# A transformer of three blocks: the slots of weights on both sides of each stage border run token block by token block, with four split and four raw weight buffers

## The edit

Three slots before each border and three behind it are run for token block 0 and then for token block 1. `t_half` is half of a `t_slot`, with the same matmuls. `f_half` is an `f_slot` for 128 tokens: each matmul has half the columns, and all of the weights are loaded once for each block. Normalization, transposes and `take` are done for each block by itself, and so is the end, whose output is stored in four parts. The sums of the down slots lie in banks 0 to 3 and begin with their own first matmul. Four slots are held split (each block needs three of them at once) and four raw buffers remain; the two buffers of the `w_ada` loads stand next to them. The feed-forward order runs gate and up of turns 0 and 1 first and the last three down slots at the end. The convolution's products rotate over four pairs of banks; `w_ada` steps are spread anew over the stages. At the border into the attention the first four slots have tokens on the partitions and use `t_half`. The core of the diff, cut:

```diff
-NRAW, NHL, NADA = 6, 3, 2
+NRAW, NHL, NADA = 4, 4, 2
...
+    places = itertools.cycle((0, 2, 3, 1))
...
+    def ffn(n, w_gate, w_up, w_down, places):
+        order = [("gate", 0), ("up", 0), ("gate", 1), ("up", 1), ("down", 0)]
+        for turn in range(2, TURNS - 2):
             order += [("gate", turn), ("up", turn), ("down", turn - 1)]
-        order.append(("down", TURNS - 1))
+        order += [(kind, turn) for turn in (TURNS - 2, TURNS - 1) for kind in ("gate", "up")]
+        order += [("down", turn) for turn in range(TURNS - 3, TURNS)]
         for kind, turn in order:
             source = t_source(w_down, turn * COLS) if kind == "down" else f_source(w_gate if kind == "gate" else w_up, turn * COLS)
...
+    def f_half(name, bank, xs, tb, blocks=2, stage=None):
+
         s = at[name]
-        h = s % NHL
+        h, tok = s % NHL, slice(tb * P, tb * P + P)
         pe.wait_ge(sig("w_lo"), s + 1)
+        for b in range(blocks):
+            out = ps[:, bank + b, :].rearrange("p (a n) -> p a n", a=2)
+            for k in range(KB):
+                w = slice(k * COLS + b * P, k * COLS + b * P + P)
+                if stage is not None and b == 0 and k % 2 == 0:
+                    pe.wait_ge(sig("take_lo"), 4 * (2 * stage + tb) + k // 2 + 1)
+                if k:
+                    pe.matmul(out[:, 0, tok], lo[:, h, w], xs[:, k, 0, tok], start=False, stop=False)
+                last = pe.matmul(out[:, :, tok], hi[:, h, w], xs[:, k, :, tok], start=(k == 0), stop=(k == KB - 1))
+                if not k:
+                    pe.matmul(out[:, 0, tok], lo[:, h, w], xs[:, k, 0, tok], start=False, stop=False)
...
+    def turn(stage, source, tb):
+        for first in range(2):
+            for p in (first, first + 2):
+                for k in range(2):
+                    feature = (2 * p + k) * P
+                    tr = pe.transpose(c.turned_pair(stage, tb, p, k), source[:, feature:feature + P], c.ident[:, :])
+            tr.then_inc(sig("turned"), 1)
...
+    def first_slots(names, banks, xs, stage, ready, value, source):
+
+        f_half(names[0], banks[0], xs, 0, 2, stage)
+        f_half(names[1], banks[1], xs, 0)
+        pe.wait_ge(sig(ready), value)
+        turn(stage, source, 1)
+        f_half(names[2], banks[2], xs, 0)
+        f_half(names[0], banks[0], xs, 1, 2, stage)
+        f_half(names[1], banks[1], xs, 1)
+        f_half(names[2], banks[2], xs, 1)
+
...
-    def open_sums():
-        for n in range(4):
-            pe.matmul(ps[:, 4 + n, :], c.zeros16[:, :], c.zeros16[:, 0:1].to_broadcast([P, 512]), start=True, stop=False, skip_group_check=True)
...
+    def feed_forward(n):
+
+        up(n, 1)
+        pe.wait_ge(sig("gate_sum"), n * TURNS + 2)
+        down(n, 0)
+        for turn_ in range(2, TURNS - 2):
+            gate(n, turn_)
+            up(n, turn_)
             down(n, turn_ - 1)
+        for turn_ in (TURNS - 2, TURNS - 1):
+            gate(n, turn_)
+            up(n, turn_)
 
...
-    t_slot("w_out768", 0, xs_b, 6, False, False)
+    t_half("w_out768", 0, xs_b, 6, 0, False, False)
...
-    t_slot("w_out256", 0, xs_b, 2, False, True)
-
-    for tb in range(NT):
-        pe.wait_ge(sig(f"scr{tb}"), 2)
-        turn(c.scr, 4, tb)
-    feed_forward(0, None, 0)
-
...
+    t_half("w_out256", 0, xs_b, 2, 0, False, True)
+    t_half("w_out768", 0, xs_b, 6, 1, False, False)
+    t_half("w_out0", 0, xs_b, 0, 1, False, False)
+    pe.wait_ge(sig("normed"), 3)
+    turn(FFN0, c.scr[0], 0)
+    t_half("w_out256", 0, xs_b, 2, 1, False, True)
+
+    first_slots(("gate0.0", "up0.0", "gate0.1"), (4, 6, 0), c.x_of[0], FFN0, "normed", 4, c.scr[1])
+    feed_forward(0)
+    down_half(0, TURNS - 3, 0)
+    down_half(0, TURNS - 2, 0)
+    pe.wait_ge(sig("gate_sum"), TURNS)
+    ada_finish(0, 4)
+    down_half(0, TURNS - 1, 0)
+    down_half(0, TURNS - 3, 1)
+    down_half(0, TURNS - 2, 1)
+    pe.wait_ge(sig("x_added"), 3)
+    turn(CONV, c.x_res[:, 0, :], 0)
+    down_half(0, TURNS - 1, 1)
+
...
+    t_half("conv_out3", 0, xs_b, 6, 0, False, True)
+    t_half("conv_out1", 0, xs_b, 2, 1, False, False)
+    t_half("conv_out2", 0, xs_b, 4, 1, False, False)
+    pe.wait_ge(sig("normed"), 5)
+    turn(FFN1, c.scr[0], 0)
+    t_half("conv_out3", 0, xs_b, 6, 1, False, True)
...
+    def take(stage, tb):
+
+        dst, tok = xs[TAKE_TO[stage]], slice(tb * P, tb * P + P)
+
+        def scaled(p):
+            for k in range(2):
+                scale, shift = c.modulation(stage, 2 * p + k)
+                src = c.turned_pair(stage, tb, p, k)
+                if shift is None:
+                    made = dve.tensor_scalar(c.pairs[:, p, k, :], src, scale, None, ALU.mult)
+                else:
+                    made = dve.tensor_scalar(c.pairs[:, p, k, :], src, scale, shift, ALU.mult, ALU.add)
+            made.then_inc(sig("take_tmp"), 1)
+
+        def low_part(p):
+            dve.wait_ge(sig("take_hi"), 4 * (2 * stage + tb) + p + 1)
+            dve.tensor_tensor(dst[:, 2 * p:2 * p + 2, 1, tok], c.pairs[:, p, :, :], dst[:, 2 * p:2 * p + 2, 0, tok].bitcast(F32),
                               ALU.subtract).then_inc(sig("take_lo"), 1)
 
-        for j in range(KB // 2):
-            use = ("take_lo", 4 * stage + j + 1)
-            if j % 2 == 0:
-                h = HALF_OF[use]
-                for k in (2 * j, 2 * j + 1):
-                    scale, shift = c.modulation(stage, k)
-                    dve.wait_ge(sig("turned"), 4 * TURN_OF[stage] + j + 1)
...
+    def ln_sum(stage, tb, held, name):
+
+        total, minus_mean, sq, r, shift = c.norm_pieces(tb)
+        if tb == 0:
+            dve.wait_ge(sig("block0_done"), held)
+        else:
+            dve.wait_ge(sig("w_used"), at[name] + 1)
+        step(dve.tensor_tensor(c.scr[tb], c.tokens_out(0)[tb], c.row_gain[1], ALU.mult))
+        step(dve.scalar_tensor_tensor(c.scr[tb], c.x_res[:, tb, :], DEEPNORM_ALPHA, c.scr[tb], ALU.mult, ALU.add, accum_out=total))
+        dve.tensor_scalar(minus_mean, total, -1.0 / (32 * D), None, ALU.mult).then_inc(sig("ln_mean"), 1)
+
+    def ln_scale(stage, tb, rstd):
+        total, minus_mean, sq, r, shift = c.norm_pieces(tb)
+        dve.wait_ge(sig("rstd"), rstd)
+        dve.wait_ge(sig("ln_mean"), 2 * stage + tb + 1)
+        step(dve.scalar_tensor_tensor(shift, minus_mean, 32.0, r, ALU.mult, ALU.mult))
+        dve.tensor_scalar(c.scr[tb], c.scr[tb], r, shift, ALU.mult, ALU.add).then_inc(sig("normed"), 1)
 
...
+    add_rms(0, 3, c.row_gain[2])
+    pre_norm(0, 4)
+    low(at["up0.0"])
+    take(FFN0, 0)
+    add_rms(1, 5, c.row_gain[2])
+    low(at["gate0.1"])
+    pre_norm(1, 6)
+    take(FFN0, 1)
+    feed_forward(0)
+
...
+        for side in range(2):
+            part = slice(side * 512, side * 512 + 512)
+            dve.scalar_tensor_tensor(c.x_res[:, tb, part], c.x_res[:, tb, part], r, c.row_gain[2][:, part],
+                                     ALU.mult, ALU.add).then_inc(sig("out_ok"), 1)
```

More of the change, by code:

```diff
@@ L1 @@
+import itertools
 import math
@@ L49, in half_uses @@
 def half_uses():
[L51 to L64, removed]
+    takes = lambda stage: [("take", stage, tb) for tb in range(NT)]
+    sums = lambda names: [("f_sum", name) for name in names]
+    uses = takes(MIX) + sums(SUMS[:9]) + takes(FFN0) + takes(CONV) + sums(SUMS[9:21]) + takes(FFN1)
+    uses += takes(FOXKV) + takes(FOXQ) + sums(SUMS[21:]) + takes(FFN2)
+    last, half_of, free_by, side = {}, {}, {}, 0
+    for use in uses:
+        if use[0] == "take":
+            halves, signal = (0, 1), ("take_lo", 4 * (2 * use[1] + use[2]) + 4)
+        else:
+            halves, signal = (side,), ("f_sum", SUM[use[1]])
+            half_of[use[1]], side = side, 1 - side
+        free_by[use] = sorted({last[h] for h in halves if h in last})
+        for h in halves:
+            last[h] = signal
     for stage, ffn in ((CONV, 1), (FOXKV, 2)):
-        for j in range(2):
-            free_by[("take_lo", 4 * stage + j + 1)] = ("up_sum", TURNS * ffn)
-    return {use: (n + 1) % 2 for use, n in number.items()}, free_by
+        free_by[("take", stage, 0)] = [("up_sum", TURNS * ffn)]
+    return half_of, free_by
 HALF_OF, HALF_FREE = half_uses()
@@ L148, in weight_slots @@
     fox += [(f"fo{n}", t_source(t["attn_w_o_2"][0], n * 2 * P)) for n in range(4)]
-    for n, (name, source) in enumerate(fox):
-        slots.append((name, source, (n + 1) % 3))
-    ffn(2, t["ffn_w_gate_2"][1], t["ffn_w_up_2"][1], t["ffn_w_down_2"][1], 3)
+    places = itertools.cycle((1, 0))
+    for name, source in fox:
+        slots.append((name, source, next(places)))
+    ffn(2, t["ffn_w_gate_2"][1], t["ffn_w_up_2"][1], t["ffn_w_down_2"][1], itertools.cycle((0, 2, 3, 1)))
     return slots
@@ L158, in source, with ada_places @@
         return w[part * 2 * P:(part + 1) * 2 * P, :].rearrange("(k p) n -> p k n", p=P)[:, :, col:col + D]
[L160 to L166, removed]
+    chunks = [(t["w_ada_2"][0], n * D) for n in range(6)]
```

(215 more changed lines are left out.)

833 lines of the change are left out of this document (381 added, 452 removed).

## The computation

```python
def first_block(x, pre_mix_norm, post_mix_norm, pre_ffn_norm, post_ffn_norm, w_in, w_out,
              lru_conv_w, lru_conv_b, lru_wa, lru_ba, lru_wx, lru_bx, lru_lambda,
              gla_gate_w2, gla_gate_b, gla_norm, rel_bias, w_ffn_gate, w_ffn_up, w_ffn_down):
    for l in range(DEPTH):
        h = rms_norm(x, pre_mix_norm[l])
        mix = hybrid_mixer(h, w_in[l], lru_conv_w[l], lru_conv_b[l], lru_wa[l], lru_ba[l],
                           lru_wx[l], lru_bx[l], lru_lambda[l], gla_gate_w2[l], gla_gate_b[l],
                           gla_norm[l], rel_bias)
        x = x + rms_norm(mix @ w_out[l], post_mix_norm[l])
        h = rms_norm(x, pre_ffn_norm[l])
        f = (jax.nn.silu(h @ w_ffn_gate[l]) * (h @ w_ffn_up[l])) @ w_ffn_down[l]
        x = x + rms_norm(f, post_ffn_norm[l])
    return x


def short_conv_mixer(h, w_in, conv_w, w_out):
    """y = W_out( B * conv_w3( C * V ) ), with [B | C | V] = h @ W_in (single combined projection).
    conv_w (CONV_WIDTH, D) is depthwise and causal (left-padded)."""
    d = h.shape[-1]
    gb, gc, v = jnp.split(h @ w_in, 3, axis=-1)
    u = gc * v
    conv = lax.conv_general_dilated(
        u, conv_w[:, None, :].astype(u.dtype),
        window_strides=(1,), padding=[(CONV_WIDTH - 1, 0)],
        dimension_numbers=("NWC", "WIO", "NWC"), feature_group_count=d)
    return (gb * conv) @ w_out

def shared_kv(x, c, w_ada_kv, b_ada_kv, w_k, w_v, w_f, b_f):
    """K, V and cumulative log forget gates, computed once from the stream after the last A layer."""

def second_block(x, c, w_ada, b_ada, conv_w_in, conv_w, conv_w_out, w_ada_kv, b_ada_kv,
              w_k, w_v, w_f, b_f, attn_w_q, attn_w_o, ffn_w_gate, ffn_w_up, ffn_w_down,
              ln1_g, ln1_b, ln2_g, ln2_b):
    c_act = jax.nn.silu(c)
    k = v = log_fcum = None
    for l in range(DEPTH_2):
        sh1, sc1, g1, sh2, sc2, g2 = jnp.split(c_act @ w_ada[l] + b_ada[l], N_MOD, axis=-1)
        h = modulate(x, sh1, sc1)
        if l < N_A:
            y = short_conv_mixer(h, conv_w_in[l], conv_w[l], conv_w_out[l])
        else:
            if l == N_A:
                k, v, log_fcum = shared_kv(x, c, w_ada_kv, b_ada_kv, w_k, w_v, w_f, b_f)
            j = l - N_A
            y = forgetting_attention(h, attn_w_q[j], k, v, log_fcum, attn_w_o[j])
        x = layer_norm(DEEPNORM_ALPHA * x + g1[:, None, :] * y, ln1_g[l], ln1_b[l])
        h = modulate(x, sh2, sc2)
        y = swiglu(h, ffn_w_gate[l], ffn_w_up[l], ffn_w_down[l])
        x = layer_norm(DEEPNORM_ALPHA * x + g2[:, None, :] * y, ln2_g[l], ln2_b[l])
    return x


def setup_inputs(seed=0):
    out = dict(first_inputs(seed))
```

## The kernel as it stood

| | |
|---|---|
| time, median of 3 | 1082.22 us (1081.7 to 1082.85) |
| the profiled execution: its time, its span | 1082.99 us, 1081.8 us |
| PE busy, mean granted clock | 989.3 us (91%), 0.922 |
| DVE, ACT, POOL busy | 787.5 (73%), 494.1 (46%), 239.2 us (22%) |
| DMA | 222.45 MB, mean 206 GB/s |
| a load of 1 MB of weights, issue to landing | 6.5 to 7.5 us |

### Profiler output for the unedited kernel

The page is one execution under the profiler, slowest core; times in us unless marked ns, Lnnn a source line. Parts: engine busy times, 40 slices in busy tenths (PEclk is TensorE's granted clock), DMA queues, the critical chain, the costliest instruction groups (busy, mean ns, idle before and its releaser), DMA issues. The chain is left out here.

```text
span 1081.8 us, 12726 instructions
## 1 busy us (share of the span) xinstructions
PE 989.3 (91%) x5132; PEld 832.2 (77%) x5132; DVE 787.5 (73%) x779; ACT 494.1 (46%) x585; POOL 239.2 (22%) x236
## 2 busy tenths in 40 slices
PE   5789886999999899999999999899999779999994
PEld 4578665888888788888888888777787558888884
DVE  6267686798988779966989898775666656555554
ACT  4265544444445345343545444455443435444441
POOL 3200513222121213425212211330010150221212
PEclk8899887999999899986999999799889869999997
DMA  7736155899899478853898985265322645465501
GB/s 234 262 100 234 39 188 174 303 319 330 304 313 325 146 242 276 269 189 116 300 324 307 326 310 174 98 204 180 123 78 79 220 149 189 161 203 192 190 1 58
DMA packets 134708, 222.45 MB, mean 206 GB/s; under 512 B 4943, under 2 KB 105714, under 8 KB 134650
## 3 DMA queue, kind: packets, MB, share of 16 engines
q1 hardware_dynamic: 117230, 156.41, 42.7%
q0 software_dynamic: 17232, 65.16, 17.7%
q10 hardware_dynamic: 188, 0.07, 0.0%
HBM read 220.56 MB, written 1.06 MB: 205 GB/s over the span
## 5 line engine op out<-in xcount | busy, mean ns | idle before, releaser
L355 PE MATMUL ps<-xs_a,hi 128*128 128x512 f32 x1448 | 518.5, 406 | 16.3 <-DVE xs_a L1085 8.5
L1073 DVE TENSOR_TENSOR lo<-raw,hi 128x2048 fp32r<-128x2048 f32 x148 | 358.8, 2439 | 75.0 <-ACT hi L722 75.0
L354 PE MATMUL ps<-xs_a,lo 128*128 128x256 f32 x1267 | 360.8, 285 | 4.8 <-DVE xs_a L1085 4.8
L355 PEld LDWEIGHTS ps<-xs_a,hi 128*128 128x128 f32 x1448 | 269.8, 193 | 73.3 <-issue 16.1
L722 ACT ACTIVATE hi<-raw 128x2048 fp32r<-128x2048 f32 x148 | 280.9, 1908 | 33.3 <-PE ps L369 20.4
L354 PEld LDWEIGHTS ps<-xs_a,lo 128*128 128x128 f32 x1267 | 245.3, 194 | 17.1 <-DVE xs_a L1085 8.4
L369 PE MATMUL ps<-hi,xs_b 128*128 128x512 f32 x784 | 226.4, 403 | 12.5 <-DVE lo L1073 6.3
L369 PEld LDWEIGHTS ps<-hi,xs_b 128*128 128x128 f32 x784 | 151.8, 195 | 47.6 <-issue 13.2
L1644 POOL TENSOR_TENSOR work<-work 128x512 f32<-128x512 f32 x33 | 68.5, 2075 | 323.2 <-ACT work L827 323.2
L1127 DVE SCALAR_TENSOR_TENSOR work<-ada_raw,c_act,work 128x1024 f32<-128x1024 f32 x98 | 129.2, 1318 | 2.1
L369 PE MATMUL ps<-lo,xs_b 128*128 128x512 f32 x392 | 124.6, 400 | 0.0
(11 more groups left out here) (274 smaller groups left out, 941.8 us busy)
## 6 DMA issues: line engine op xcount, KB each, us to landing
ada_raw<-in_w_ada POOLq DMA_DIRECT2D x48, 1024.0 KB, 5.9
raw<-in_ffn_w_gate SPq DMA_DIRECT2D x22, 1024.0 KB, 6.5
raw<-in_ffn_w_up SPq DMA_DIRECT2D x22, 1024.0 KB, 6.7
raw<-in_ffn_w_down SPq DMA_DIRECT2D x22, 1024.0 KB, 6.9
raw<-in_w_in SPq DMA_DIRECT2D x12, 1024.0 KB, 6.3
raw<-in_conv_w_in SPq DMA_DIRECT2D x12, 1024.0 KB, 7.1
raw<-in_w_ffn_gate SPq DMA_DIRECT2D x11, 1024.0 KB, 7.4
raw<-in_w_ffn_up SPq DMA_DIRECT2D x11, 1024.0 KB, 7.5
```

The lines of the kernel that those rows point to most:

```text
L354: pe.matmul(out[:, 0:S], lo[:, h, w], xs[:, k, 0, :], start=False, stop=False)
L355: last = pe.matmul(out, hi[:, h, w], xs[:, k, :, :].rearrange("p a n -> p (a n)"), start=(k == 0), stop=(k == KB - 1))
L1073: dve.tensor_tensor(c.lo[:, h, :], c.raw[:, place, :], c.hi[:, h, :].bitcast(F32), ALU.subtract).then_inc(sig("w_lo"), 1)
```

## Timing with the edit

Change in run time: +3.3%.

The changed kernel takes 1118.36 us (median of 4 runs, 1116.8 to 1119.69) against 1082.53 us: 1.033 times as long, with a 95% interval of 1.031 to 1.035. The prediction was 1059 us.

The account below looks back on a forecast made before the run. The prediction took TensorE to bound the kernel, except at the five stage borders, where it idles and then runs at a low clock. Terms -40 - 6 - 3 + 25 = -24 us gave 1059 us, between 1036 and 1090 us.

Parts of the forecast that it names:

- The price of the halved slots, 25 us: In the 12 slots with features on partitions, halving takes a slot to 7.7 us, 2.1 us more, 25 us in all.
- The stated way to a slower kernel: 128 columns cost 0.2 us or more; each halved slot pays 5 us, 60 in all, about 1093 us; slower overall: 0.24.
- The borders give back 40 of 64 us: At the five stage borders, 4 to 6 us stay lost at each, saving about 40 of 64 us.
- The halves themselves: At borders, block 0's chain hides behind some 8.3 us of block 1's matmuls, block 1's behind block 0's first slots.
- The end, 6 us: Behind the last matmul, one block rather than two is normalized, saving 6 of some 14 us.
- The matmuls on zeros, 3 us: The matmuls on zeros that open the sums go, saving 3 us.
- Four raw buffers hold: Four raw weight buffers, down from six, should just hold: a load lands in some 7 us, four slots take 22.

## Looking back

### Why the prediction was wrong

Two steps failed. The first is one that was not in the sum: where the loads and multiplications of w_ada went. The second is the term of 40 us that the borders were to give back. The prediction took the change for a change of TensorE's order, with a price in TensorE's own matmuls, and checked the weight buffers only ("the four raw buffers should just hold"). The same diff moved the w_ada steps (a load of 1 MB and its multiplications on VectorE) from 20, 8, 20 and 4 in the first feed-forward stage, the convolution, the second feed-forward stage and the attention to 17, 7, 17 and 8 (and 4 behind), let the attention's eight steps run through one buffer, and issued the convolution's last loads at the moment VectorE wanted them. That is the main cause of the measured outcome: with the steps moved back and those loads issued earlier, and everything else of the change kept, the kernel took 1092.64 us. 26 of the 36 us between 1082.5 and 1118.4 us are gone then, and the attention is 169 us long instead of 192 (172 before).

That explains why the kernel got slower by so much, and not the whole distance to the forecast. The sum had -24 us and the kernel measured +36. Of these 60 us w_ada has 26. Another 29 are the second step: with w_ada out of the way TensorE's lost time (idle, or at the low clock) fell by 17 us where 46 were forecast, 40 at the borders and 6 at the end. The last 5 are a difference between executions: the profiled one of that run took 1088.2 us, the median is 1092.6. Even without the w_ada error the change would have been 10 us slower and not 24 us faster.

Point by point:

- **The price of the halved slots, 25 us.** Right. A pair for one block, with 256 and 128 columns, takes 0.23 us, so a slot 7.4 us in halves against 5.5 us, 22 us for twelve; with the first three slots behind four borders run whole, TensorE's work is 22 us less. In the whole kernel it rose by 22 us. The stated way to a slower kernel, 128 columns at 0.2 us or more, did not happen: they take 0.06 us between starts, and the pair 0.23.
- **The borders give back 40 of 64 us.** In windows around the same borders, nearly: 64 us fell to 27. Over the whole kernel, no. Part of it came back outside the windows. At the first border the wait shrank, but 5.6 us of output matmuls of block 1, which had run before the mixer's last output slot could start (at 157 us in both kernels), now run behind it. Ahead of that slot TensorE now stands 6.6 us idle where it was 2.2, and the three halved slots follow: the stretch up to the third gate slot takes 210.2 us against 210.0. In feed-forward 1 lost time rose from 14.6 to 20.3 us, and it is 22.2 with w_ada out of the way; at its start TensorE waits 4.6 us within the halved slots for VectorE's splits of the activations, where such waits were 0.8. In the whole kernel the lost time then falls from 156 to 139 us, the 17 us above. The gain seen in a window was not one of the kernel: 22 us more work against 17 us less lost is 5 us longer in the profiled execution, 10 us in the medians.
- **The halves themselves.** They do hide what they were said to hide, and more. With the first three slots run whole, the last ones still in halves, the kernel took 1146 us, 28 us more. But most of what they hide the kernel before did not have: at the same work as before (927 and 926 us) that run lost 221 us of TensorE's time against 156, and the w_ada error accounts for some 26 of these 65 us. The rest comes with the block-wise order, and in part perhaps with that run's first slot, which waits for both blocks' whole split.
- **The end, 6 us.** 4.1 us: 9.7 us pass behind the last matmul instead of 13.8.
- **The matmuls on zeros, 3 us.** Right: the 12 of them had 3.1 us of busy time and are gone.
- **Four raw buffers hold.** In the steady feed-forward turns, yes: 16.6 us for each turn before and after, with no wait. The start of the attention, which now has two raw buffers, is 8 us longer (54.9 us against 47.2 from its first matmul to its first scores), and stays so with w_ada out of the way (55.5). Whether the buffers or the order of the splits there do it was not tried.

Shown by runs: the convolution's late loads cost 8 us (loads issued earlier, alone: 1110.5 us), the landing waits in the attention 7.5 us (loads cut to 16 columns, which leaves out most of that part of w_ada, alone: 1110.9 us), together 17 us (1101.4 us). That the number of multiplications in the attention counts beside the waits follows from the 13 us by which the stage is shorter still when four steps leave it. No run kept the eight steps and gave them a second buffer; the other one holds the attention's own matrices there.

### What to carry to other kernels

When a diff reorders one engine's work, list what else it moves, and ask of each load how long before its use it is issued. One buffer, with load and use in turn on an engine that runs in order, puts the whole latency (5.9 us for 1 MB here, the median of 48 loads) in front of everything behind it. An engine at 73% busy isn't slack if the path runs through its program. And a loss that is read from a window around a border is a gain only if what has been pulled out of the window isn't added next to it: cut both kernels at the same points of the program.

### What the runs showed of the hardware

Where every matmul has new weights, fewer columns stopped paying. 256 and 128 columns in turn, each with a load of 128 columns of weights, take 0.23 us for two, 0.115 us each, and the weight loads start 0.11 to 0.12 us apart. At the rate of the whole slots (768 columns in 0.35 us) the 384 columns would take 0.175 us, an estimate. The Trainium skill (TensorE: Matmul & The Clock Gate, section LDWEIGHTS (loading the stationary operand)) gives a weight load in ns as its columns over 1.2, which makes 107 ns of 128 columns. The trace agrees, within 8 ns.

The granted clock was lower where TensorE had longer gaps. In the window at the first border it idled 9.6 of 20 us before the change, 7.3 of them at a stretch, and the mean clock was 0.66, between its levels of 1.2 and 2.4 GHz; after the change, with 3.7 us idle in 20 and no gap over 2.3, it stayed at 1.00. The 6.6 us gap ahead of that window, from 150.5 to 157.0 us, was followed by 0.57 (155 to 160 us) and 0.74 (160 to 165 us). In the attention it is 0.83 after the change, 0.85 with the small loads and 0.90 with the w_ada steps moved back.
